# Another order of the head pairs in the odd attention layer

**Profile.** How to read it: one execution, slowest core, us unless ns; L and a number is a source line. 1 busy time by engine, 2 the same in 40 slices (tenths; PEclk the granted TensorE clock), 3 DMA queues, 4 the chain that set the end, 5 groups by cost and what they waited for, 6 DMA issues and landing times.

```text
span 1240.0 us, 18559 instructions
## 1 busy us (share of the span) xinstructions
PE 1226.5 (99%) x7013; PEld 1063.4 (86%) x7013; DVE 967.7 (78%) x1218; ACT 703.3 (57%) x1061; POOL 135.4 (11%) x249
## 2 busy tenths in 40 slices
PE   8999999999999999999999999999999999999998
PEld 7989888888778989998889888888888998888887
DVE  5867999977885798898788688997685898676654
ACT  6555555556465555555677566555564243755552
POOL 5000000010000211111133201120010010000000
PEclk9999999999999999999999999999999999999999
DMA  9746777665562798893132448997456587386540
GB/s 325 236 153 219 241 248 239 223 198 182 184 204 68 236 331 309 314 334 115 55 122 69 137 170 291 392 391 262 170 200 208 171 309 267 123 292 211 179 160 34
DMA packets 153649, 265.77 MB, mean 214 GB/s; under 512 B 6092, under 2 KB 110480, under 8 KB 153584
## 3 DMA queue, kind: packets, MB, share of 16 engines
q1 hardware_dynamic: 134560, 204.75, 48.8%
q0 software_dynamic: 18544, 59.65, 13.7%
q10 hardware_dynamic: 480, 0.49, 0.1%
HBM read 263.78 MB, written 1.08 MB: 214 GB/s over the span
## 4 chain that ended last, share of the span: by engine, by line
PE 87%; DVE 8%; ACT 2%; issue 2%; POOL 1%; DMA 0%; POOLq 0%; ACTq 0%; DVEq 0%
PE ps L1948 24%; PE ps L1928 17%; PE ps L1931 9%; PE ps L1914 4%; PE ps L1913 4%; PE ps L1912 4%; DVE w_lo L1141 2%; PE ps L1991 2%; PE ps L1992 2%; PE ps L1993 2%; PE ps L2055 2%; PE ps L1969 2%; PE ps L1971 2%; PE ps L1970 2%; PE ps L2057 2%
## 5 line engine op out<-in xcount | busy, mean ns | idle before, releaser
L1141 DVE TENSOR_TENSOR w_lo<-raw,w_hi 128x2048 fp32r<-128x2048 f32 (+3 forms) x211 | 434.1, 2071 | 32.2 <-ACT w_hi L580 31.9
L580 ACT ACTIVATE w_hi<-raw 128x2048 fp32r<-128x2048 f32 (+3 forms) x213 | 368.7, 1737 | 61.6 <-PE ps L1948 51.1
L1928 PE MATMUL ps<-xn,w_hi 128*128 128x512 f32 x976 | 244.9, 393 | 0.1
L1928 PEld LDWEIGHTS ps<-xn,w_hi 128*128 128x128 f32 x976 | 178.3, 189 | 35.3 <-issue 1.6
L1931 PEld LDWEIGHTS ps<-xn,w_lo 128*128 128x128 f32 x976 | 133.1, 190 | 9.6
L1931 PE MATMUL ps<-xn,w_lo 128*128 128x256 f32 x976 | 136.1, 283 | 0.0
L1948 PE MATMUL ps<-w_hi,a_hi 128*128 128x512 f32 x432 | 134.7, 393 | 0.2 <-DVE a_lo L1853 0.2
L661 ACT ACTIVATE work<-ps 128x512 f32<-128x512 f32 x61 | 36.3, 594 | 171.7 <-PE ps L1931 171.7
L1948 PE MATMUL ps<-w_lo,a_hi 128*128 128x512 f32 x432 | 133.6, 390 | 0.0
L1948 PE MATMUL ps<-w_hi,a_lo 128*128 128x512 f32 x432 | 133.3, 390 | 0.0
L1912 PE MATMUL ps<-xn,w_hi 128*128 128x256 f32 x432 | 122.8, 284 | 0.0
(11 more groups left out here) (362 smaller groups left out, 2007.7 us busy)
## 6 DMA issues: line engine op xcount, KB each, us to landing
raw<-in_ffn_w SPq DMA_DIRECT2D x64, 1024.0 KB, 5.6
side<-in_ada_w POOLq DMA_DIRECT2D x96, 512.0 KB, 6.1
raw<-in_ffn_w_in SPq DMA_DIRECT2D x40, 1024.0 KB, 5.2
raw<-in_ffn_w_out SPq DMA_DIRECT2D x32, 512.0 KB, 5.2
raw<-in_gm_w_in SPq DMA_DIRECT2D x16, 1024.0 KB, 6.5
raw<-in_od_w_in SPq DMA_DIRECT2D x12, 1024.0 KB, 5.4
raw<-in_gm_w_out SPq DMA_DIRECT2D x8, 1024.0 KB, 5.7
raw<-in_ev_w_in SPq DMA_DIRECT2D x7, 1024.0 KB, 12.4
```

Source lines behind the costliest of these rows:

```text
L580: nc.scalar.activation(w_hi[s][:, 0:w], raw[s][:, 0:w], ACT.Copy).then_inc(hi_done, 1)
L1141: nc.vector.tensor_tensor(w_lo[s][:, 0:w], raw[s][:, 0:w], w_hi[s][:, 0:w].bitcast(F32), ALU.subtract)\
L1928: nc.tensor.matmul(o, hi, xn[:, 512 * k:512 * k + 512], start=k == 0, stop=False)
```

**Starting point.**

| | us |
|---|---|
| median of 3 runs | 1241.67 (1241.65 to 1241.72) |
| span of the profiled execution | 1240.0 |
| TensorE matmul busy | 1226.5 (99%) |
| TensorE weight load busy | 1063.4 (86%) |
| VectorE busy | 967.7 (78%) |
| ScalarE busy | 703.3 (57%) |
| GpSimd busy | 135.4 (11%) |

**Task.**

```python
# heads 0..7
logits = q_i @ k.T * ATTN_SCALE + f_i[..., :, None] - fcum[..., None, :]
logits = jnp.where(kpos[None, :] <= qpos[:, None], logits, -jnp.inf)
# heads 8..15
l_own = q_i @ k_own.T * ATTN_SCALE
l_own = jnp.where(dist_own >= 0, l_own + rel_bias[t5_bucket(dist_own)], -jnp.inf)
# both
out = softmax(logits) @ v
y = concatenate([y_c, y_d]) @ w_out
```

**Patch.** The pairs are taken in the order 0, 1, 4, 2, 5, 3, 6, 7. Banks, buffers and semaphore counts follow the place in the order, tables and columns follow the head. The gate row moves from columns 1024 to 1407 of a_hi to 1536 to 1919, the flip matrix from 1408 to 1920, since pairs 4 and 5 now write columns 1024 to 1535 before the gate row and the flip matrix are done with.

```diff
+        AT_PAIRS = [0, 1, 4, 2, 5, 3, 6, 7]
+        at_head = [2 * AT_PAIRS[q // 2] + q % 2 for q in range(HEADS)]
+        at_gated = [sum(n < FOX for n in at_head[:q + 1]) for q in range(HEADS)]
...
-        gate_row = a_hi[:, 1024:1408]
+        gate_row = a_hi[:, 1536:1920]
...
-                src = s if i < FOX else at_bank(i)
+                src = s if at_head[i] < FOX else at_bank(i)
...
-                nc.scalar.activation(a_hi3[:, i // 2, :], at_out_bank(i)[:, 0:S], ACT.Copy).then_inc(AT["ohi"], 1)
+                nc.scalar.activation(a_hi3[:, AT_PAIRS[i // 2], :], at_out_bank(i)[:, 0:S], ACT.Copy).then_inc(AT["ohi"], 1)
...
-        flip = a_hi[:, 1408:1408 + P]
+        flip = a_hi[:, 1920:1920 + P]
...
-                if i < FOX:
-                    f = [zf[:, 4, 8 * t + i:8 * t + i + 1] for t in range(TT)]
+                n = at_head[i]
+                if n < FOX:
+                    f = [zf[:, 4, 8 * t + n:8 * t + n + 1] for t in range(TT)]
...
-                    dve.wait_ge(AT["s_sb"], 3 * i + 3)
+                    dve.wait_ge(AT["s_sb"], 3 * at_gated[i])
...
-                heads = (i, i + 1)
-                if i == FOX:
+                places = (i, i + 1)
+                if at_head[i] == FOX:
                     pe.wait_ge(bias_in, 48)
-                if i == FOX + 2:
+                if at_head[i] == FOX + 2:
                     pe.wait_ge(rb_ready, 48)
-                elif i == FOX + 4:
+                elif at_head[i] == FOX + 4:
                     pe.wait_ge(rows_out, 48)
-                for n in heads:
-                    if 4 <= n < FOX + 4:
-                        pe.wait_ge(AT["s_sb"], 3 * (n - 4) + 3)
-                    elif n >= 4:
-                        pe.wait_ge(AT["exp"], 2 * (n - 4) + 2)
-                    o = at_bank(n)[:, 0:3 * P]
+                for q in places:
+                    n = at_head[q]
+                    if q >= 4 and at_head[q - 4] < FOX:
+                        pe.wait_ge(AT["s_sb"], 3 * at_gated[q - 4])
+                    elif q >= 4:
+                        pe.wait_ge(AT["exp"], 2 * (q - 4) + 2)
+                    o = at_bank(q)[:, 0:3 * P]
```

More of the change, by code:

```diff
@@ L1431, in at_out @@
                 dve.wait_ge(AT["ohi"], i // 2 + 1)
-                nc.vector.tensor_tensor(a_lo3[:, i // 2, :], at_out_bank(i)[:, 0:S], a_hi3[:, i // 2, :].bitcast(F32), ALU.subtract)\
+                b = AT_PAIRS[i // 2]
+                nc.vector.tensor_tensor(a_lo3[:, b, :], at_out_bank(i)[:, 0:S], a_hi3[:, b, :].bitcast(F32), ALU.subtract)\
                     .then_inc(AT["a_ready"], 1)
@@ L2250, in at_scores @@
                                 nc.tensor.matmul(o[:, c0:c0 + x1 - x0], flip, y[:, x0:x1], start=c0 == 0 and y is t5[0], stop=False)
-                qk = [(at_bank(n), at_qk[HD * (n % 2):HD * (n % 2) + HD, n // 2, :], at_qk[HD * (n % 2):HD * (n % 2) + HD, 8 + n // 2, :])
-                      for n in heads]
+                qk = [(at_bank(q), at_qk[HD * (q % 2):HD * (q % 2) + HD, at_head[q] // 2, :],
+                       at_qk[HD * (q % 2):HD * (q % 2) + HD, 8 + at_head[q] // 2, :]) for q in places]
                 for o, q, k in qk:
@@ L2269, in at_sums @@
                 heads = []
-                for n in (i, i + 1):
-                    r = HD * (n % 2)
-                    heads.append((at_out_bank(i)[r:r + HD, :], slice((n // 2) * P + r, (n // 2) * P + r + HD), at_pt[n % 2]))
+                for q in (i, i + 1):
+                    r, b = HD * (q % 2), at_head[q] // 2
+                    heads.append((at_out_bank(i)[r:r + HD, :], slice(b * P + r, b * P + r + HD), at_pt[q % 2]))
                 for o, d, pt in heads:
```

**Forecast.** TensorE's gaps in the eight pairs, some 1.5 us, were taken to bound the gain at about 0.12%. Terms of 1.2 + 0.4 us, the load wait cancelling the saved gaps, gave 1.6 us later, 1243.3 us; range 1241.2 to 1244.8 us.

**Effect.** About level: a run takes 0.24% more time than it did.

| | before | after |
|---|---|---|
| median of 17 runs each, us | 1241.80 | 1245.19 |
| lowest, us | 1241.61 | 1243.53 |
| span of the profiled execution, us | 1240.0 | 1243.6 |
| that execution's own time, us | | 1245.31 |

The ratio on record is 1.0024 (95% interval 1.0018 to 1.0030), and the medians alone give 1.0027: slower by a quarter of a per cent. One of the 17 executions of the kernel before took 2468.22 us, about twice the others; nothing on record says why, and it does not enter the ratio. The times of the changed kernel do not scatter around one value. Seven of the 17 lie between 1243.53 and 1243.87 us (mean 1243.72), ten between 1245.12 and 1246.47 us (mean 1245.57), and nothing in between. The mean granted TensorE clock over the whole span is 0.999 to 1.000 in the first group and 0.997 to 0.999 in the second. The profiled execution belongs to the second.

What follows compares the result with a forecast made beforehand.

Steps and rivals of the forecast that it cites:

- a term put 0.2 us too high: Third place: eight bias matmuls instead of two gate matmuls ahead of its sums, perhaps 0.4 us of delay on ScalarE's chain.
- the 0.6 us that was put at nothing: Fifth place: net cost of TensorE's 1.5 us wait for the second biased pair's tables, taken as cancelled by saved gaps.
- No work is added, and the gain is bounded by TensorE's gaps, some 1.5 us: Eight pairs: work unchanged; TensorE's gaps add up to some 1.5 us, bounding the gain at about 0.12%.
- Making third place biased frees nothing, because ScalarE's exponential sets the pace there: Third place: its second head's reciprocal waited 0.24 us for ScalarE's exponential, so a biased pair there frees nothing.
- A gated pair in sixth place brings a step of 1.2 us: Sixth place: a gated pair adds about 1.2 us to VectorE's chain, where TensorE had run without a gap.
- TensorE waits about 1.5 us for the tables, but the saved gaps and VectorE's needs cancel that: Fifth place: tables wanted about 355.0, landing about 356.5 us; the wait mostly replaces 0.49 and 0.27 us gaps and VectorE's time.

**Why the prediction was right in direction and too small.**

The main cause, in one sentence: the new order puts a second gated pair behind third place, which lengthens one step of VectorE's chain (from one pair's last reciprocal to the next pair's) from 3.52 to 4.65 us, and it asks for the second biased pair's bias tables before they have landed, so that TensorE stands still for 1.46 us and then, in the profiled execution and by their times in most, runs at half clock. The forecast was 1243.3 us, 1.6 us slower than the 1241.67 us known then; the kernel took 1245.19 us in the median, 0.4 us above the range given (1241.2 to 1244.8). Counted by the ratio of 1.0024 on 1241.67 us it is 1244.7 us, just inside. A time within 0.2% of before had been given a chance of 0.77, and what came, slower by more than that, 0.20. The faster executions, seven of 17, lie at 1243.5 to 1243.9 us, close to the forecast, but in part by luck: a term put 0.2 us too high hides a third of the 0.6 us that was put at nothing.

- *No work is added, and the gain is bounded by TensorE's gaps, some 1.5 us.* The first part is right: the counts of instructions are equal. The bound was not put to the test, as no order tried came out faster than before; the gaps add up to 22.40 - 20.73 = 1.67 us, and one of 0.29 us was passed over among the largest.
- *Making third place biased frees nothing, because ScalarE's exponential sets the pace there.* Right. In the changed kernel the reciprocal in third place waits 0.43 us for ScalarE instead of 0.24. With the gated pair left in third place, the first biased pair in fourth and a gated one in fifth, the kernel took 1241.82 us, the time of before (1241.80 beside it): the gated pair that left third place was free there. The delay put at 0.4 us for the eight bias matmuls in third place was 0.2 us (a step of 6.43 us instead of 6.22).
- *A gated pair in sixth place brings a step of 1.2 us.* Right: 4.65 instead of 3.52 us, 1.13 us. In a run with the order kept, but the second biased pair scored with the first one's tables, so that its own bias is left out and no late load is waited for, the kernel took 1243.04 us, 1.24 us over the kernel before, and the step of 4.65 us stayed. With that gated pair in fifth place instead, and the second biased pair in sixth, where its tables have landed, the kernel took 1243.22 us.
- *TensorE waits about 1.5 us for the tables, but the saved gaps and VectorE's needs cancel that.* This is the step that failed. The wait itself was forecast from the landing times of before and came out at 1.46 us. What it costs was put at nothing; wait and slow clock together cost 2.13 us (the step to fifth place takes 5.57 instead of 3.44 us), and without the late load the median falls by 2.15 us. With TensorE kept busy on discarded matmuls until the tables landed, the profile shows a step to fifth place of 4.04 us: 0.60 us is left of the wait.
- *What the prediction left out:* the granted clock. Behind the wait it falls to 0.50, 1.2 GHz, and eight bias matmuls take 1.87 us instead of 1.17. The step to fifth place becomes 5.57 us, so the slow clock costs 1.53 us in the profiled execution. With TensorE kept busy in the wait the clock stayed at 1.00 and the matmuls took 1.19 us, though the tables came no earlier; the median was 1244.07 us. That profile is of the fastest of 11 executions, so the split into 0.60 and 1.53 us holds for the two profiled executions; by the medians it is 1.03 and 1.12 us.

The terms of the profiled execution are then 0.10 (the loop begins later) + 0.21 (third place) + 0.60 (wait) + 1.53 (clock) + 1.13 (sixth place) = 3.57 us; its span grew by 3.6 us. Without the clock's term it is 2.0 us, which is where the lower group of executions lies (1243.72 - 1241.80 = 1.9 us). The two groups differ by 1.85 us, and ten of 17 executions are in the upper one. That all ten had the same fall of the clock, and the other seven none, is inferred from their mean clocks and not seen in a trace of each. By an estimate the sizes agree: the groups' mean clocks, 0.9996 and 0.9983, differ by 1.6 us of the span, and half clock from 357.0 to 360.4 us in the profile loses 1.7 us.

That the clock follows what TensorE did before is also what the Trainium skill says in "TensorE: Matmul & The Clock Gate", part 1: in its words, "the default state is throttled, and activity releases the throttle", with 1.2 and 2.4 GHz as the two levels. The trace agrees on the levels (0.50 and 1.00). The same section of the Trainium skill says that the point at which the clock rises at the start of a kernel varies between runs; whether its fall in the middle of one does was not seen here in a trace, but the two groups of times would fit it.

Open are the spread of 1.1 us among ten of the 11 executions with TensorE kept busy, and the eleventh at 1246.49 us; their mean clock does not show the cause, and the landing time of the tables in each of them was not seen. Nor was it in the two groups of the changed kernel, so that why some executions keep the clock is open too.

**What to carry to other kernels.**

When two kinds of work are to take turns, first find the places where the heavier kind is free because another engine sets the pace; spreading it evenly moves it out of them. Here a gated pair in third place cost nothing and one in sixth place cost 1.13 us, without any change in the work. Before a consumer is moved forward, compare the landing time of its data with the moment at which it will now be asked for, and ask of a new wait of TensorE two prices: its own, and that of the matmuls behind it if they run at half clock.

**What had not been expected of the hardware.**

A gap of 1.46 us in an otherwise busy TensorE came before a fall of the granted clock to 0.50 in the profiled execution, and with that gap filled with matmuls the clock stayed at 1.00; in another order, with gated pairs in fourth and fifth place, gaps of 1.06 and, a turn later, 0.27 us came before a fall too (eight bias matmuls in 2.00 us). Seven of 17 executions of the changed kernel have the times and mean clocks of a kernel without the fall; how long TensorE stood still in these was not seen. Gaps of 0.49 and 0.27 us in the same turns, in the kernel before and in the changed order without the late tables, left it at 1.00. The slow clock cost what nothing else hid: 1.53 us in the changed kernel, where the slow matmuls held up VectorE's chain, and about 0.44 us in that other order, where VectorE's chain was nearly as long. And, by the inference from the mean clocks, it made the time of a kernel two-valued, 1243.7 or 1245.6 us, where most executions of the kernel before lie within half a microsecond (13 of 17 from 1241.6 to 1242.0 us).
